# A two-layer hybrid decoder on one core: router logits from turned residual sums, and tile 0's norms between the layers on ScalarE

**Trace summary.** One profiled execution on the slowest core, in us unless ns is written; L12 is line 12 of the kernel. 1 busy time (PEld: TensorE's weight loads), 2 busy tenths in 40 slices (PEclk: granted clock), 3 DMA queues, 4 the chain that ended last, 5 costly groups with the idle time before them and its releaser, 6 DMA issues. The chain is left out here.

```text
span 774.9 us, 9643 instructions
## 1 busy us (share of the span) xinstructions
PE 672.7 (87%) x3630; PEld 537.5 (69%) x3630; DVE 568.9 (73%) x795; ACT 341.5 (44%) x537; POOL 60.2 (8%) x37
## 2 busy tenths in 40 slices
PE   1498999899499999999756999988967999999991
PEld 1398987679386666666446998876956766666650
DVE  5898986788886767677486996777688866665527
ACT  5345346621555545453223355374155445454520
POOL 3001000601000000001010000043010000000001
PEclk9999999999589999999956899999977999999995
DMA  8999857021729999998942993360162899999711
GB/s 348 381 324 381 303 196 279 18 76 52 281 89 343 393 376 390 387 367 316 368 166 62 318 360 149 99 229 0 56 245 81 289 396 396 365 351 328 261 55 57
DMA packets 81694, 192.39 MB, mean 248 GB/s; under 512 B 10980, under 2 KB 42980, under 8 KB 81636
## 3 DMA queue, kind: packets, MB, share of 16 engines
q1 hardware_dynamic: 75232, 184.73, 65.0%
q10 hardware_dynamic: 6408, 6.96, 2.8%
HBM read 190.60 MB, written 1.05 MB: 247 GB/s over the span
## 5 line engine op out<-in xcount | busy, mean ns | idle before, releaser
L1104 DVE TENSOR_TENSOR e_lo<-e_ring,e_hi 128x2048 fp32r<-128x2048 f32 x64 | 146.6, 2290 | 73.3 <-ACT e_hi L688 73.2
L688 ACT ACTIVATE e_hi<-e_ring 128x2048 fp32r<-128x2048 f32 x64 | 122.1, 1907 | 4.2 <-DMA e_ring<-in_w 4.2
L1963 PE MATMUL bank<-e_ring,hT 128*128 128x512 f32 x256 | 116.9, 600 | 4.2 <-ACT hT L919 4.2
L1908 PE MATMUL bank<-e_hi,us_hi 128*128 128x512 f32 x256 | 101.5, 404 | 0.0
L1908 PE MATMUL bank<-e_hi,us_lo 128*128 128x512 f32 x256 | 98.4, 393 | 0.0
L1963 PEld LDWEIGHTS bank<-e_ring,hT 128*128 128x128 f32 x256 | 48.9, 192 | 53.8 <-issue 51.7
L1628 PE MATMUL bank<-w_hi,u_hi 128*128 128x256 f32 (+2 forms) x224 | 67.8, 302 | 18.4 <-DVE u_lo L1098 15.8
L999 DVE SCALAR_TENSOR_TENSOR mod_acc<-ada_ring,c_col,mod_acc 128x1024 f32<-128x1024 f32 x59 | 74.2, 1279 | 12.0 <-DMA ada_ring<-in_w_ada 11.4
L1908 PE MATMUL bank<-e_lo,us_hi 128*128 128x512 f32 x256 | 69.1, 392 | 0.0
L1628 PE MATMUL bank<-w_lo,u_hi 128*128 128x256 f32 (+2 forms) x224 | 66.9, 299 | 0.0
L1628 PE MATMUL bank<-w_hi,u_lo 128*128 128x256 f32 (+2 forms) x224 | 66.8, 298 | 0.0
(11 more groups left out here) (282 smaller groups left out, 1364.2 us busy)
## 6 DMA issues: line engine op xcount, KB each, us to landing
e_ring<-in_w SPq DMA_DIRECT2D x128, 512.0 KB, 5.9
e_ring<-in_w SPq DMA_DIRECT2D x32, 1024.0 KB, 7.7
ada_ring<-in_w_ada SPq DMA_DIRECT2D x59, 512.0 KB, 8.1
w_ring<-in_w_in SPq DMA_DIRECT2D x20, 1024.0 KB, 7.6
ada_open<-in_w_ada SPq DMA_DIRECT2D x37, 512.0 KB, 8.7
w_ring<-in_w_out SPq DMA_DIRECT2D x8, 1024.0 KB, 5.0
w_ring<-in_w_in SPq DMA_DIRECT2D x2, 1056.0 KB, 7.4
ln_gb<-in_ln_g ACTq DMA_DIRECT2D x4, 512.0 KB, 5.5
```

The source lines that it names most:

```text
L688: nc.scalar.activation(e_hi[slot][:], e_ring[E_RAW[c % len(E_RAW)]][:], ACT.Copy).then_inc(e_hi_ready, 1)
L1104: V.tensor_tensor(e_lo[slot][:], e_ring[slot][:], e_hi[E_HIGH[c % len(E_HIGH)]][:].bitcast(F32), ALU.subtract).then_inc(e_lo_ready, 1)
L1908: return pe.matmul(dst, u[:, k, cols], w[:, :, k % (KC // 2), :], start=start, stop=stop)
L1963: mm = pe.matmul(bank[banks[half]][:, :], hT[:, c * P:(c + 1) * P], w[:, c, half * 512:(half + 1) * 512], start=(start and c == 0), stop=( ...
```

**Starting point.**

| what | value |
|---|---|
| time, median of 3 runs | 776.06 us (774.76 to 778.26) |
| the profiled execution: its time, its span | 776.79 us, 774.9 us |
| TensorE (PE) busy | 672.7 us, 87% of the span, 3630 instructions |
| VectorE (DVE) busy | 568.9 us, 73%, 795 |
| ScalarE (ACT) busy | 341.5 us, 44%, 537 |
| GpSimd (POOL) busy | 60.2 us, 8%, 37 |
| moved by DMA | 192.39 MB, mean 248 GB/s |
| mean granted TensorE clock | 0.928 |

**Task.**

```python
mod = silu(c) @ w_ada[l] + b_ada[l]                  # sh1, sc1, g1, sh2, sc2, g2
u   = layer_norm(x) * (1.0 + sc1) + sh1
mix = concat(four mixers of (u @ w_in[l])) @ w_out[l]
x   = layer_norm(DN_ALPHA * x + g1 * mix) * ln1_g[l] + ln1_b[l]     # first norm
u2  = layer_norm(x) * (1.0 + sc2) + sh2                             # second norm
scores = sigmoid(u2 @ w_router)                      # 16 experts in 4 groups
# best group by its two best biased scores, then two experts in it, gates from the scores
ffn = grouped_moe(u2, scores, b_router, w1[l], w3[l], w2[l])
x   = layer_norm(DN_ALPHA * x + g2 * ffn) * ln2_g[l] + ln2_b[l]     # post norm
```

**Change tried.** Six things are changed.

1. The router's logits. Before, the second norm's rows were turned, evicted with scale and shift, and multiplied with the router's weights. Now the raw residual sums of the first norm are turned (`turn_sums`), evicted by ScalarE as they are (`evict_sums`), and multiplied with a table: the router's weights times the second norm's scale column and times ln1_g. Three more tables (weights times scale times ln1_b, weights times scale, weights times shift) are summed over the columns by matmuls with ones (`table_sums`), so that every row of the result bank holds the sums. VectorE puts the logits together out of these, the two means and the two inverse roots, in ten operations of 16 columns, with their sign turned; the sigmoid has scale -1. The tables are made by GpSimd in four products, between its root 2 and root 3. Tile 0's sums are turned within the output projection, behind step (t=1, s=0). The second norm's variance has its own place (`mv2`, `var` and `rstd` 4 and 5).
2. The rows of the second norm are still made, for the sort. `xn_hi` of tile 0 has its own memory now; the low parts (`norm_low(1)`) and the first expert piece's (`up_low(l, 0)`) stand behind the slots, and `gated(1, 0)`, the first gated product of tile 1, before the second norm of tile 0.
3. The first five expert pieces wait for 5, 6, 7, 8 and 8 projection steps.
4. SyncE issues layer 1's first w_in tile before the two last w_ada pieces of the expert stage.
5. Behind the experts both tiles' gated sums come first. Tile 0's moments are then taken by ScalarE (`moments`, by Copy and Square with a running sum), the post norm's and in layer 0 the entry norm's too, and ScalarE writes tile 0's entry-normed rows (`seam_ready`). Tile 1 stays on VectorE. In layer 1 the same order stands behind the last expert, without an entry norm.
6. TensorE turns both tiles before the first w_in step in both layers, and both tiles' evictions are shared by ScalarE (k 0 to 3) and VectorE (k 4 to 7).

The diff, cut to its core:

```diff
-                if l > 0:
-                    load_w(l, 0)
...
-                sp.wait_ge(*Y(mix_done, 2 * W_OUT_TILES))
                 for c in range(len(E_RAW)):
+                    sp.wait_ge(*Y(mix_done, min(W_OUT_TILES + 1 + c, 2 * W_OUT_TILES)))
                     load_up(l, c)
...
+                    if e == N_EXP - 1 and l < DEPTH - 1:
+                        load_w(l + 1, 0)
                     for i in ada_beside(l, e):
...
+                def column(ap):
+                    return ap.unsqueeze(2).to_broadcast([P, KC, N_EXP])
+                nc.gpsimd.tensor_tensor(tables[:, :, 2, :], w_rt[:], column(mcol[:, 1, 1, :]), ALU.mult).then_inc(table_step, 1)
...
+                pool.wait_ge(*Y(table_step, 1))
+                nc.gpsimd.tensor_tensor(tables[:, :, 0, :], tables[:, :, 2, :], column(ln_col[:, 0, :]), ALU.mult)
...
                 for t in range(NT):
                     root(3 + 2 * t, slice(t, t + 1))
-                    root(4 + 2 * t, slice(t, t + 1))
...
+            def moments(t, chain_sem, done):
                 total, less, squares = (entry_sums[:, t, i:i + 1] for i in range(3))
+                nc.scalar.activation(xn[:, t, :], x_sb[:, t, :], ACT.Copy, accum_out=total).then_inc(chain_sem, 1)
+                act.wait_ge(chain_sem, done + 1)
+                nc.scalar.activation(less, total, ACT.Copy, scale=-1.0 / D).then_inc(chain_sem, 1)
+                act.wait_ge(chain_sem, done + 2)
+                nc.scalar.activation(xn[:, t, :], x_sb[:, t, :], ACT.Square, bias=less, accum_out=squares).then_inc(chain_sem, 1)
+                act.wait_ge(chain_sem, done + 3)
+                return nc.scalar.activation(var[:, t:t + 1], squares, ACT.Copy, scale=1.0 / D, bias=LN_EPS)
...
+            def evict_sums(t):
+                act.wait_ge(*Y(mix_done, 2 * W_OUT_TILES))
+                for half in range(2):
+                    act.wait_ge(*Y(xt_done, (NT + t) * KC + 4 * half + 4))
+                    nc.scalar.activation(uT[:, 4 * half:4 * half + 4, t * P:(t + 1) * P],
+                                         bank[4 + 2 * t + half][:, :].rearrange("p (k s) -> p k s", k=4),
+                                         ACT.Copy).then_inc(ut_act, 1)
...
                 norm_high(0)
-                evict_x(4, 1, 0)
+                evict_sums(0)
                 up_high(l, 0)
-                evict_x(4, 1, 1)
+                evict_sums(1)
+                up_high(l, 1)
+                act.wait_ge(*Y(logit_ready, 1))
+                nc.scalar.activation(score[:].rearrange("p t e -> p (t e)"), rt[:, 98:130], ACT.Sigmoid,
+                                     scale=-1.0).then_inc(score_ready, 1)
...
+                act.wait_ge(M.summed, 1)
+                moments(0, M.norm_act, 0).then_inc(var_ready, 1)
+                if l < DEPTH - 1:
+                    less, offset = entry_sums[:, 0, 1:2], entry_sums[:, 0, 3:4]
+                    act.wait_ge(*Y(x_done, 1))
+                    moments(0, M.norm_act, 3).then_inc(seam_var, 1)
+                    act.wait_ge(entry_rstd, NT + 1)
...
+                                         scale=rstd[:, 0:1]).then_inc(seam_ready, 1)
...
+            def gated_sums(t):
+                    dve.wait_ge(*Y(moe_done, (1, 3, 3, 4)[2 * t + half]))
+                    link(V.tensor_tensor(xn[:, t, part], bank[2 * t + half][:, :], gate_row[:, 1, part], ALU.mult))
+                    ins = V.scalar_tensor_tensor(out=x_sb[:, t, part], in0=x_sb[:, t, part], scalar=ALPHA,
+                                                 in1=xn[:, t, part], op0=ALU.mult, op1=ALU.add)
+                    if t == 0 and half == 1:
+                        ins.then_inc(M.summed, 1)
+                    else:
+                        link(ins)
...
+                def first_norm(t):
+                    variance(t)
+                    dve.wait_ge(ln_in, 64 * l + 32)
...
+                    dve.wait_ge(*Y(rstd_ready, 3 + 2 * t))
                     dve.wait_ge(*Y(xt_done, (NT + t + 1) * KC))
...
                     dve.wait_ge(*Y(rstd_ready, 4 + 2 * t))
+                    V.tensor_scalar(xn[:, t, :], x_sb[:, t, :], mv2[:, t, 0:1], rstd[:, 4 + t:5 + t], ALU.subtract,
+                                    ALU.mult).then_inc(xn_ready, 1)
...
+                first_norm(0)
+                gated(1, 0).then_inc(v, 1)
+                chain[0] += 1
+                second_norm(0)
+                dve.wait_ge(v, chain[0])
+                summed(1, 0)
+                norm_low(0)
+                link(gated(1, 1))
+                summed(1, 1)
+                first_norm(1)
+                lg = [rt[:, 98 + t * N_EXP:98 + (t + 1) * N_EXP] for t in range(NT)]
+                raw = [bank[0][:, t * N_EXP:(t + 1) * N_EXP] for t in range(NT)]
+                of_g, of_b, of_scale, of_shift = (bank[0][:, SUMS + q * N_EXP:SUMS + (q + 1) * N_EXP] for q in range(4))
+                def on_both(step):
+                    for t in range(NT):
+                        ins = step(t)
+                    link(ins)
+                dve.wait_ge(*Y(logits, NT))
+                on_both(lambda t: V.tensor_scalar(lg[t], of_g, mv[:, t, 0:1], None, ALU.mult))
...
+                dve.wait_ge(*Y(rstd_ready, 6))
+                for t in range(NT):
+                    ins = V.scalar_tensor_tensor(out=lg[t], in0=lg[t], scalar=rstd[:, 4 + t:5 + t], in1=of_shift,
+                                                 op0=ALU.mult, op1=ALU.subtract)
+                ins.then_inc(logit_ready, 1)
+                second_norm(1)
                 nc.vector.sem_inc(ln1_used, 1)
...
+                norm_low(1)
+                up_low(l, 0)
                 up_low(l, 1)
...
+                    gated_sums(t)
+                dve.wait_ge(ln_in, 64 * l + 64)
+                dve.wait_ge(M.norm_act, 3)
...
+                statistics(1, 0)
+                shift_out(0, 7)
+                statistics(1, 1)
+                variance(1)
...
+                shift_out(1, 8)
+                if l < DEPTH - 1:
+                    dve.wait_ge(*Y(x_done, 2))
+                    entry_variance(1, 0)
+                    dve.wait_ge(entry_rstd, NT + 2)
+                    normalise(1).then_inc(entry_ready, 1)
...
+            def turn_sums(t):
+                pe.wait_ge(*Y(sum_done, t + 1))
+                for k in range(KC):
+                    c0 = (k % 4) * P
+                    mm = pe.transpose(bank[4 + 2 * t + k // 4][:, c0:c0 + P], x_sb[:, t, k:k + KC * (P - 1) + 1:KC], ident)
+                    mm.then_inc(xt_done, 1)
+            def table_sums():
+                pe.wait_ge(*Y(table_ready, 1))
+                for k in range(KC):
+                    pe.matmul(bank[0][:, SUMS:SUMS + 4 * N_EXP], ones, tables[:, k, :, :].rearrange("p q e -> p (q e)"),
+                              start=(k == 0), stop=(k == KC - 1))
             def router(t):
                 for k in range(KC):
+                    if k % 4 == 0:
+                        pe.wait_ge(*Y(ut_act, KC + 2 * t + k // 4 + 1))
+                    mm = pe.matmul(bank[0][:, t * N_EXP:(t + 1) * N_EXP], uT[:, k, t * P:(t + 1) * P], tables[:, k, 0, :],
                                    start=(k == 0), stop=(k == KC - 1))
                     if k == 0:
                         then_free(mm)
...
-                    pe.wait_ge(entry_ready, NT * l + (t + 1))
+                    if l > 0 and t == 0:
+                        pe.wait_ge(seam_ready, 1)
+                    else:
+                        pe.wait_ge(entry_ready, NT * l + (t + 1) if l == 0 else NT + 1)
                     turn_x(0, t)
-                    if l > 0 and t == 0:
-                        w_step(l, 0, 0)
                 if l == 0:
                     first_columns()
                 for n in range(NW_IN):
-                    for half in range(1 if l > 0 and n == 0 else 0, 2):
+                    for half in range(2):
...
+                        if t == 1 and s == 0:
+                            turn_sums(0)
+                table_sums()
+                router(0).then_inc(logits, 1)
+                turn_sums(1)
+                router(1).then_inc(logits, 1)
```

198 lines of the change are left out of this document (96 added, 102 removed).

**Estimate beforehand.** TensorE bounds the kernel, so edits pay only where it waits: before the experts, at the seam, in the tail. Gains 3.8 + 4.0 + 7.8 + 3.5 + 2.2 = 21.3 off 776.79 give 755.5, stated 755; range 748 to 763.

**Outcome.** Change in run time: -3.1%.

The changed kernel takes 752.15 us (median of 4 executions, 748.74 to 755.48) against 775.70 before (774.76 to 778.26); the ratio is 0.9691, interval 0.9638 to 0.9744. The profiled execution is one of 753.65 us around a span of 751.5, against 776.79 around 774.9.

A forecast was written before the change was run, and what follows sets the result against it.

The forecast's parts named there:

- B, the moved load: End of layer 0's experts: w_in tile lands earlier, so the last down product and first gated sum do; 4.0 us, range 2 to 5.
- The rival with late w_ada pieces: Moved load: tile comes no earlier and VectorE is held by late w_ada pieces; gain 0.5 us, 758.5 us, chance 0.1.
- C, the seam: Between the layers: w_in's second half step 25.2 us behind the first gated sum, not 32.97; gain 7.8, range 6 to 9.
- E, the tail: After the last expert: last write starts at 768.2 to 768.4 instead of 770.53; gain 2.2 us, range 1.5 to 2.6.
- D, the clock behind the seam: Layer 1's w_in half steps after the seam: part of the half-clock loss comes back; 3.5 us, range 0 to 6.
- A, the router: Output projection to first expert, both layers: selection 3.3 us earlier, part given back behind it; net 3.8 us, range 0 to 8.
- the rival with the good clock: Router stretch and behind the seam: good clock gives gains of 7 and 5.5 us; 749.5 us, chance 0.13.
- The sign "13.2 us after the projection's end": Router stretch: in the new profile the selection starts about 13.2 us after the projection's end, against 16.5.
- Tables: GpSimd before its first root: four products of 1.5 us each, from near 168.7 to 175, hidden before 180.4.
- the late tables: Router: GpSimd's table products hold the roots by 6 us in each layer; 767 us, chance 0.04.
- the slow layer-1 projection: Half clock goes on through layer 1's projection, 2.0 us per half step; 797 us if all 24, chance 0.03.
- The rival of the low clock: Router, tables and turns at 1.2 GHz, no return behind the seam: gains 0 to -1 and 0; 762 us, chance 0.17.

The follow-up runs named there:

- experiment 2: Kernel before with only layer 1's first w_in tile issued ahead of the last two w_ada pieces: 769.74 us, ratio 0.9926.
- experiment 4: Changed kernel with layer 1's first w_in tile behind the last two w_ada pieces again: 756.46 us, ratio 0.9762.
- experiment 8: Changed kernel with all seam and tail norms on VectorE; new TensorE order and shared evictions kept: 759.96 us, ratio 0.9805.
- experiment 10: The changed kernel again, unaltered: 752.16 us, ratio 0.9702.
- experiment 1: Changed kernel with only the router part: old seam, old tail and both old load orders: 776.60 us against 774.74 for the kernel before.
- experiment 5: Changed kernel with the first five expert pieces again waiting for all 8 output-projection steps: 764.95 us, ratio 0.9873.
- experiment 6: Changed kernel with the old expert-piece waits, and ScalarE evicting both tiles' sums before the first piece's high part: 758.06 us, ratio 0.9798.
- experiment 9: Kernel before with only the early waits of the first five expert pieces (5, 6, 7, 8, 8 steps): 775.46 us against 775.39.
- experiment 11: Changed kernel with GpSimd instead of VectorE making the first expert piece's low part: 755.18 us, ratio 0.9728.

**Why the prediction was right or wrong.**

The time, 752.15 us for 755, lay in the range, and the places were the forecast ones. That the sum is so near is in part luck: between the profiled executions 23.4 us were won for 21.3, and in that the router gave 4.5 us more than its term, while the clock gave 1.6 less behind the seam and 2.0 less at the start. By its steps:

- **B, the moved load: right.** 4.0 forecast, 4.3 between the traces, 4.2 in experiment 2, 4.3 by the medians of experiment 4. The rival with late w_ada pieces fell: VectorE was late, but by no more than was counted (5.3 us from product to gated sum, 5.32 found).
- **C, the seam: right.** Second half step 25.2 behind the first gated sum, 24.9 found; TensorE did not wait for the first turn beyond 0.85 us. The term counts up to the second half step; in experiment 8, with the norms on VectorE, that step waits until 29.4, so ScalarE's norms are needed for it. By experiment 2's trace 1.3 of the 8.0 us may come with the moved load (31.6 for 33.0, old seam).
- **E, the tail: right.** 2.2 and 2.2.
- **D, the clock behind the seam: 3.5 forecast, 1.9 in the profiled pair**, and 4.4 with experiment 10's profile of the same kernel. It is not one number: the low stretch lies elsewhere in each execution. The range of 0 to 6 held both.
- **A, the router: the term was too small, and its reason incomplete.** Forecast 3.8 for both layers with a range of 0 to 8, measured 8.3 between the traces, just outside that range (in experiment 10's profile 7.3). It came near the 7 that the rival with the good clock gave A; that rival's 5.5 for D did not come. Two sizes in it failed. The clock: I let the turn and router 1 run at the half clock (ready 9.5 us behind the projection), but it held through the turn (1.00 in it, 0.60 in router 1), and router 1 ended 7.8 us behind. TensorE has no gap between the projection and the turn now; that this keeps the clock up is argued, not shown. The selection so started 5.0 and 5.2 us earlier, counted from the projection's first matmul, and not 3.3. And the time given back behind the selection was 0.6 and 1.4 us, not 1.0 and 1.8. The sign "13.2 us after the projection's end" is 202.4 less 189.2, the old projection's end; from 190.45, the end that the term gave the new one, it is 12.0, against 10.4 found.
- **The step left out.** Experiments 1, 5, 6 and 9 show that term A needs ScalarE to evict tile 1's sums without standing at a late expert piece: by an early load it is whole, by another order of ScalarE a part of it. The sum had no term for the five changed waits, and named no cover for tile 1's eviction, though the trace of before shows ScalarE waiting for this piece:

```profile
195.29 1.91 ACT L688 ACTIVATE e_hi<-e_ring 128x2048 fp32r<-128x2048 f32 x1 [2.00 <-DMA e_ring<-in_w]
```

The wait cost nothing there: tile 1's turned rows came only at 199.4, and experiment 9, which takes it away, gains nothing. With rows ready at 196.4 the same late piece costs 4 us in router 1's start. I had put ScalarE's eviction behind the turn without asking what stands between them in its queue. Had the change kept the old waits, the forecast of 755 would have been 10 us off (764.95).
- **Tables: hidden, as forecast.** In layer 0 GpSimd's four products took 2.28 and three times 1.38 us, for 1.5 each, and ended at 176.9, ahead of its root at 182.66. In layer 1 they took 2.30 and three times 0.40. TensorE never waited for them.
- **Rivals.** The late tables, the load that comes no earlier and the slow layer-1 projection did not come about; the low clock came about in w_in's first half steps of layer 0, in a place that no case had; the stretch up to the output projection took 2.0 us longer. The rival of the low clock had these same steps, at 1.00 in the trace of before, as its argument against: this was one execution's clock.

**What to carry to other kernels.**

When an edit makes an operand ready earlier, read the consumer's engine queue backwards from it: what stands ahead of it there may wait for something whose wait cost nothing before. Two edits can be worth nothing, or less, alone and several us together (here 0 and -1.9 alone, and 12.8 lost when one of them is taken out of the whole), so undo the parts one at a time from the whole as well as adding them one at a time to the old kernel. An engine that is idle is no free helper where its work can hold up the engine on the path: here GpSimd's 4.5 us made a 0.8 us operation of VectorE take 3.9.

**What the runs showed of the hardware that was not expected.**

**VectorE and GpSimd hold each other up, operation by operation.** Besides experiment 11, the roots show it the other way round. The trace of before has the first direction too: a VectorE operation on 4 columns beside GpSimd's subtraction, which began at 133.73 and ended at 138.25:

```profile
136.17 2.11 DVE L1290 TENSOR_SCALAR ssum<-ssum,lam 128x4 f32<-128x4 f32 x1
```

Timeline of the kernel after, GpSimd and VectorE:

```profile
194.98 1.52 POOL L596 TENSOR_TENSOR rstd<-var,neg_half 128x1 f32<-128x1 f32 x1 [7.02 <-DVE var L1058]
200.00 0.55 POOL L596 TENSOR_TENSOR rstd<-var,neg_half 128x1 f32<-128x1 f32 x1 [3.50 <-DVE var L1468]
...
194.81 1.28 DVE L1458 SCALAR_TENSOR_TENSOR tmp<-x_sb,mv,ln_gb 128x1024 f32<-128x1024 f32 x1
```

A root of one column takes 0.55 us, or 1.4 to 1.5 where VectorE is in a scalar_tensor_tensor on two 1024-wide rows of on-chip memory; all nine roots that start beside such an operation with 1 us or more of it to come end 0.4 us behind it, and those beside an operation that reads a result bank, or beside none, take 0.55 or 0.56. So each norm's chain waits about 0.5 us between its scaled and its shifted write. The other order would hardly win it back: if the root went first and the scaled write waited for it, the two would take 0.55 and 1.28, 1.83 us, against 1.8 now where nothing stands between them, 191.89 to 193.68 in the trace of before (an estimate from these rows, not tried). The tables' products fit: three of 128x128 take 0.40 us each alone, in layer 1, and 1.38 beside VectorE's running sum in layer 0:

```profile
172.81 1.38 POOL L630 TENSOR_TENSOR arena<-w_rt,mcol 128x128 f32<-128x128 f32 x1
...
531.01 0.40 POOL L630 TENSOR_TENSOR arena<-w_rt,mcol 128x128 f32<-128x128 f32 x1
```

The Trainium skill (SBUF — State Buffer, "SBUF: two separate sides") says that the two engines share a port pair as an exclusive lock, held for the whole instruction, by whichever starts first of a GpSimd operation and a VectorE operation that runs in a two-port mode or reads two inputs from SBUF; these traces agree, with 3.93 for 0.81 us in one direction and 1.52 for 0.55 in the other. No row says in which mode the second norm's write runs; it takes 0.81 us for 1024 columns, where an operation on two such rows takes 1.28. The prediction took 1.5 us as a root's own price.

**The clock's low stretches are not tied to the code.** Layer 0's first w_in half steps ran at the full clock in six of the twelve experiments' profiles and at a mean of some three quarters of it in the other six, 11.0 for 14.2 us, and the low stretch behind the seam came or not in two executions of one kernel, worth 2.5 us. A low clock costs only where TensorE is what the others wait for: experiment 8's profile has 0.50 in the stretch from 20 to 30 us as well, with TensorE busy for 3.5 us of the 10, and lost nothing by it in the half steps behind, 11.0 us at the full clock. The fastest and the slowest of the changed kernel's first four executions lie 6.7 us apart.
